# Stick-breaking attention encoder block: staggered norm chains and two heads taken in turn

**Profiler page.** How to read it: one execution, slowest core, us unless ns; L and a number is a source line. 1 busy time by engine, 2 the same in 40 slices (tenths; PEclk the granted TensorE clock), 3 DMA queues, 4 the chain that set the end, 5 groups by cost and what they waited for, 6 DMA issues and landing times.

```text
span 3751.3 us, 62405 instructions; the slowest of 8 cores (3713.9 to 3751.3 us)
## 1 busy us (share of the span) xinstructions
PE 2650.0 (71%) x20848; PEld 1583.5 (42%) x20848; DVE 1975.4 (53%) x2724; ACT 1758.4 (47%) x3211; POOL 122.1 (3%) x69
## 2 busy tenths in 40 slices
PE   1556677887888888888888888850746745756746
PEld 0223344454555555555555555530423423423423
DVE  1334555666677777778778887850222222222222
ACT  2233444555666766667666776751222222222222
POOL 0000000000000000000000000000010010010010
PEclk9667777877888989898979897885868868867877
DMA  4000000000000000000000000148110111010110
GB/s 121 17 26 26 26 21 20 13 26 21 7 27 15 13 21 7 27 1 27 2 27 2 21 7 1 33 94 205 51 65 26 40 65 47 26 58 28 38 65 31
DMA packets 44456, 130.66 MB, mean 35 GB/s; under 512 B 4720, under 2 KB 11120, under 8 KB 44144
## 3 DMA queue, kind: packets, MB, share of 16 engines
q1 hardware_dynamic: 38304, 115.41, 9.5%
q0 software_dynamic: 5840, 11.27, 1.9%
HBM read 125.35 MB, written 12.58 MB: 37 GB/s over the span
## 4 chain that ended last, share of the span: by engine, by line
PE 50%; issue 14%; DVE 13%; ACT 13%; DMA 8%; POOL 1%; DVEq 1%; SPq 0%; ACTq 0%; POOLq 0%
PE B L473 7%; PE B L525 7%; PE B L713 7%; PE B L728 6%; DVE ABF L494 5%; PE B L505 5%; ACT ATS L512 4%; PE B L354 4%; PE B L507 3%; PE B L365 3%; DMA F4b<-w_up 3%; ACT YH L337 2%; DMA SBF<-g_post 2%; DVE GB L660 1%; PE B L343 1%
## 5 line engine op out<-in xcount | busy, mean ns | idle before, releaser
L494 DVE TENSOR_TENSOR_SCAN ABF<-GB,ABF,ONE 128x513 bf16<-128x513 f32 x960 | 1238.3, 1290 | 254.5 <-PE B L507 133.2
L480 ACT ACTIVATE GB<-B 128x512 f32<-128x512 f32 x1088 | 651.5, 599 | 657.8 <-DVE ABF L494 325.1
L505 PE MATMUL B<-CST,ABF 128*128 128x128 bf16 x4352 | 691.2, 238 | 80.7 <-DVE ABF L494 46.2
L512 ACT ACTIVATE ATS<-B 128x512 bf16<-128x512 f32 x1088 | 646.5, 594 | 93.9 <-PE B L507 80.6
L507 PE MATMUL B<-CST,ABF 128*128 128x128 bf16 x4352 | 688.6, 238 | 0.0
L525 PE MATMUL B<-ATS,BIG 128*64 128x128 bf16 x4352 | 476.9, 238 | 188.0 <-ACT ATS L512 184.0
L505 PEld LDWEIGHTS B<-CST,ABF 128*128 128x128 bf16 x4352 | 440.0, 106 | 334.6 <-issue 332.0
L473 PE MATMUL B<-BIG,QTB 64*128 64x512 bf16 x1088 | 474.7, 439 | 26.0 <-ACT GB L480 25.9
L507 PEld LDWEIGHTS B<-CST,ABF 128*128 128x128 bf16 x4352 | 468.0, 108 | 2.0 <-issue 0.6
L525 PEld LDWEIGHTS B<-ATS,BIG 128*64 128x64 bf16 x4352 | 301.7, 117 | 342.6 <-issue 306.9
L720 DVE TENSOR_TENSOR ATS<-UT 128x256 bf16<-128x256 f32 x256 | 108.9, 426 | 361.7 <-ACT UT L718 347.3
(11 more groups left out here) (99 smaller groups left out, 1865.5 us busy)
## 6 DMA issues: line engine op xcount, KB each, us to landing
SBF<-g_post SPq DMA_DIRECT2D x48, 512.0 KB, 3.9
F4a<-xk SPq DMA_DIRECT2D x40, 512.0 KB, 3.7
F4b<-xk SPq DMA_DIRECT2D x40, 512.0 KB, 3.7
F4a<-w_up SPq DMA_DIRECT2D x16, 512.0 KB, 6.5
F4b<-w_up SPq DMA_DIRECT2D x16, 512.0 KB, 6.4
BIG<-w_down POOLq DMA_DIRECT2D x8, 1024.0 KB, 44.6
F4a<-w_in SPq DMA_DIRECT2D x8, 512.0 KB, 4.6
F4b<-w_in SPq DMA_DIRECT2D x8, 512.0 KB, 5.0
```

The lines of the kernel that those rows point to most:

```text
L480: S.op("act", lambda e: e.activation(out=gb[g3][:, 1:513], in_=banks[2 + par][:, :], func=AF.Sigmoid, scale=-0.125), reads=[], writes=["z% ...
L494: S.op("dve", lambda e: e.tensor_tensor_scan(out=sh[par], data0=gb[g3], data1=ONE[:, 0:1].to_broadcast([128, 513]), initial=init, op0=ALU. ...
L505: e.matmul(banks[4 + par][:, j * 128:(j + 1) * 128], lhsT=sh[par][:, j * 128:j * 128 + 128], rhs=ident, start=True, stop=False)
L512: S.op("act", lambda e: e.activation(out=ats[par], in_=banks[4 + par][:, :], func=AF.Copy), reads=[], writes=["atp%d" % par, "ats%d" % par])
```

**Timings so far.**

| what | value |
|---|---|
| time, median of 2 runs (lowest to highest) | 3771.84 us (3740.87 to 3802.8) |
| the profiled execution's own time | 3753.09 us |
| its span (slowest core; all cores) | 3751.3 us (3713.9 to 3751.3) |
| busy over the span | PE 71%, VectorE 53%, ScalarE 47% |
| granted clock, slowest core | 0.811 |
| attention steps (sigmoids, scans, copies of a step) | 1088 |
| 100 to 300 us: busy PE, VectorE, ScalarE; clock | 112.23, 71.16, 55.29 us of 200; 0.72 |
| 500 to 800 us | 231.54, 183.36, 154.51 us of 300; 0.76 |
| 1200 to 2000 us | 691.95, 630.80, 543.34 us of 800; 0.90 |
| 2000 to 2500 us | 429.51, 402.40, 343.93 us of 500; 0.92 |

**Computes.**

```python
hn = rms_norm(h, g_mix_pre)
u, q, k, v = split(hn @ w_in)          # 512 columns each, 8 heads x 64
y_pool = pool_mixer(u, w_pool, pool_scale)
# attention, per head, 128 queries at a time, strictly causal:
z = q @ k.T * 64**-0.5
after = reverse_cumsum(log_sigmoid(-z)) - log_sigmoid(-z)
o = exp(log_sigmoid(z) + after) @ v
y_sb = rms_norm_per_head(o) * g_sb
h = h + rms_norm(concat[y_pool, y_sb] @ w_out)
h = h + rms_norm(sqrelu(rms_norm(h) @ w_up) @ w_down)
h = h + sigmoid(h @ w_gate) * rms_norm(p @ w_ple)
```

**Change tried.** In `proj_kv`, the thunks of the four 128-token blocks of a group are put in another order: block b starts 9 thunks after block b-1 instead of behind its last (16th) one, and where two blocks overlap their thunks alternate. The sum of squares writes its unused output into idle space (`junkA`) rather than into `hn`, the statistics have two sets of columns, and the transposed `hnT` has one name a block instead of one in all. In `attention`, the loops over `hh` and `c` change places, so that steps of the two heads of a pair alternate; a scan takes its start value from the scan two steps back, which wrote the buffer that this scan writes. The number of instructions of each kind stays.

```diff
--- before.py
+++ after.py
@@ -319,23 +319,31 @@
         xcnt = [0]
         step_ctr = [0]
 
+        junkA = SBF[:, 516:1028].bitcast(BF16)
+
         def proj_kv(m):
-            th = []
+            per_block = []
             for bi in range(4):
+                th = []
                 pos = 4 * m + bi
                 xi = xcnt[0] % 2
                 xcnt[0] += 1
                 xt = F4[xi]
                 xn = "f4%d" % xi
+                sset = bi % 2
+                tag = "A%d" % sset
+                ssc = sset
+                c0 = 24 + 4 * sset
                 th.append(lambda xt=xt, xn=xn, pos=pos: S.dma(
                     "sp", xn, [(xt[:, :], xk[pos * 128:(pos + 1) * 128, :])], writes=[xn]))
-                th.append(lambda xt=xt, xn=xn: S.op(
-                    "act", lambda e: e.activation(out=hn, in_=xt[:, :], func=AF.Square, accum_out=ST[:, 0:1]),
-                    reads=[xn], writes=["hn", "ssA"]))
-                th.extend(rstd_thunks(0, 24, 1.0 / D, "A", 2))
-                th.append(lambda xt=xt, xn=xn: S.op(
-                    "act", lambda e: e.activation(out=hn, in_=xt[:, :], func=AF.Copy, scale=ST[:, 24:25]),
-                    reads=[xn, "rA"], writes=["hn"]))
+                th.append(lambda xt=xt, xn=xn, ssc=ssc, tag=tag: S.op(
+                    "act", lambda e: e.activation(out=junkA, in_=xt[:, :], func=AF.Square,
+                                                  accum_out=ST[:, ssc:ssc + 1]),
+                    reads=[xn], writes=["junkA", "ss" + tag]))
+                th.extend(rstd_thunks(ssc, c0, 1.0 / D, tag, 2))
+                th.append(lambda xt=xt, xn=xn, c0=c0, tag=tag: S.op(
+                    "act", lambda e: e.activation(out=hn, in_=xt[:, :], func=AF.Copy, scale=ST[:, c0:c0 + 1]),
+                    reads=[xn, "r" + tag], writes=["hn"]))
 
                 def tr8(e):
                     inst = None
@@ -346,7 +354,7 @@
                 th.append(lambda bi=bi: S.op(
                     "dve", lambda e: e.tensor_copy(out=hnT[:, :, bi * 128:(bi + 1) * 128],
                                                    in_=Bbf[0][:, :].rearrange("p (a t) -> p a t", a=8)),
-                    reads=[], writes=["b0", "hnT"]))
+                    reads=[], writes=["b0", "hnT%d" % bi]))
 
                 def vmm(e, bi=bi):
                     inst = None
@@ -354,10 +362,19 @@
                         inst = e.matmul(banks[1][:, :], lhsT=hnT[:, kc, bi * 128:(bi + 1) * 128],
                                         rhs=WINV[:, kc, 1536:2048], start=(kc == 0), stop=(kc == 7))
                     return inst
-                th.append(lambda vmm=vmm: S.op("pe", vmm, reads=["hnT", "win"], writes=["b1"]))
+                th.append(lambda vmm=vmm, bi=bi: S.op("pe", vmm, reads=["hnT%d" % bi, "win"], writes=["b1"]))
                 th.append(lambda pos=pos, m=m: S.op(
                     "act", lambda e: e.activation(out=V[:, pos, :], in_=banks[1][:, :], func=AF.Copy),
                     reads=[], writes=["b1", "V%d" % m]))
+                per_block.append(th)
+            stagger = 9
+            keyed = []
+            for bi, th in enumerate(per_block):
+                for k, t_ in enumerate(th):
+                    keyed.append((k + bi * stagger, bi, k, t_))
+            keyed.sort(key=lambda z: (z[0], z[1]))
+            out = [z[3] for z in keyed]
+            allT = ["hnT%d" % bi for bi in range(4)]
             for pr in range(4):
                 def kmm(e, pr=pr):
                     inst = None
@@ -365,11 +382,11 @@
                         inst = e.matmul(banks[1][:, :], lhsT=WINV[:, kc, 1024 + pr * 128:1024 + (pr + 1) * 128],
                                         rhs=hnT[:, kc, :], start=(kc == 0), stop=(kc == 7))
                     return inst
-                th.append(lambda kmm=kmm: S.op("pe", kmm, reads=["hnT", "win"], writes=["b1"]))
-                th.append(lambda pr=pr, m=m: S.op(
+                out.append(lambda kmm=kmm: S.op("pe", kmm, reads=allT + ["win"], writes=["b1"]))
+                out.append(lambda pr=pr, m=m: S.op(
                     "dve", lambda e: e.tensor_copy(out=KT[:, pr, m * 512:(m + 1) * 512], in_=banks[1][:, :]),
                     reads=[], writes=["b1", "KT%d" % m]))
-            return th
+            return out
 
         def proj_own(m):
             qp = m % 2
@@ -384,7 +401,7 @@
                                             lhsT=WINV[:, kc, 512 + pr * 128:512 + (pr + 1) * 128],
                                             rhs=hnT[:, kc, 0:128], start=(kc == 0), stop=(kc == 7))
                     return inst
-                S.op("pe", qmm, reads=["hnT", "win"], writes=["b1"])
+                S.op("pe", qmm, reads=["hnT0", "win"], writes=["b1"])
                 S.op("dve", lambda e: e.tensor_copy(out=QTB[:, qp * 512:(qp + 1) * 512], in_=banks[1][:, :]),
                      reads=[], writes=["b1", "QT%d" % qp])
             th.append(t_q)
@@ -399,7 +416,7 @@
                                             lhsT=WINV[:, kc, gi * 128:(gi + 1) * 128],
                                             rhs=hnT[:, kc, 0:144], start=(kc == 0), stop=(kc == 7))
                     return inst
-                S.op("pe", umm, reads=["hnT", "win"], writes=["b1"])
+                S.op("pe", umm, reads=["hnT0", "hnT1", "win"], writes=["b1"])
                 S.op("act", lambda e: e.activation(out=UT[:, rd * 288:(rd + 1) * 288],
                                                    in_=banks[1][:, 0:288], func=AF.Copy),
                      reads=[], writes=["b1", "uT"])
@@ -453,8 +470,8 @@
             nch = 16 - m
             steps = []
             for pr in range(4):
-                for hh in range(2):
-                    for c in range(nch):
+                for c in range(nch):
+                    for hh in range(2):
                         steps.append((pr, hh, c))
             K = len(steps)
             base = step_ctr[0]
@@ -489,8 +506,8 @@
                     init = 1.0
                     rds = ["gb%d" % g3, "one"]
                 else:
-                    init = sh[1 - par][:, 512:513]
-                    rds = ["gb%d" % g3, "one", "sh%d" % (1 - par)]
+                    init = sh[par][:, 512:513]
+                    rds = ["gb%d" % g3, "one", "sh%d" % par]
                 S.op("dve", lambda e: e.tensor_tensor_scan(
                     out=sh[par], data0=gb[g3], data1=ONE[:, 0:1].to_broadcast([128, 513]),
                     initial=init, op0=ALU.mult, op1=ALU.mult),
```

**Predicted.** Attention was taken as bound by VectorE's scans where little background work runs, then by the buffer ring; 3,760 - 110 (scan gap) - 50 (staggered projections) = 3,600 us, range 3,510 to 3,700.

**Effect.** The edit saved 3.7% of the run time.

| | changed kernel | kernel before |
|---|---|---|
| time, median (lowest to highest, runs) | 3620.89 us (3594.61 to 3696.11, 13) | 3749.16 us (3740.72 to 3802.8, 10) |
| ratio, 95% interval | 0.9634 (0.9591 to 0.9677) | 1 |
| span of the profiled execution | 3634.5 us (cores 3581.1 to 3634.5) | 3751.3 us |

By the ratio the change takes 3.7% off, 0.0366 x 3749 = 137 us; the two medians lie 128 us apart. Medians and extremes are of all executions; ratios leave out those in which one die was disturbed (a lower granted clock and a longer time).

A forecast was written before the change was run, and what follows sets the result against it.

The forecast's parts named there:

- the scan's wait for its predecessor: Attention on VectorE: a 0.17 us semaphore gap before each scan, removed by alternating heads; 0.13 us off some 850 steps, about 110 us.
- the overlapping blocks: Projections, mainly in the first groups: staggering cuts VectorE and ScalarE waits in the norm chain; 40 us plus 10 us.
- The mechanism of the scan's wait: Attention on VectorE: each scan waits 0.17 us because it reads its predecessor's last element; alternating heads removes that gap.
- The next limit: Attention, once the gap goes: the buffer cycle holds at 1.33 us a step, before VectorE alone at about 1.21 us.
- the ring through sigmoid, copy, V product and transposes: Attention buffers: a scan's end frees a sigmoid, leading to the buffer three steps on; 2.69 plus 1.29 us per three steps.
- The size of that term: Attention scans: 0.13 us taken off some 850 of the 1,088 steps, about 110 us.
- The strongest way to the other side: Late attention: TensorE sets the pace through projections, the gap becomes a wait for transposes, bunches still stall scans; about 3,740 us.
- The staggered chain: Norm chain of the projections, where VectorE and ScalarE wait in turn: about 40 us for all groups, 10 us for the opening projection.
- the opening: The opening projection, which has no attention beside it: staggering saves 10 us.

**Why the prediction was right in the sum and wrong in the size of its two terms.**

**The outcome.** The kernel takes 3620.89 us against 3749.16, a ratio of 0.9634 or 137 us less; 3,600 us (3,510 to 3,700) was forecast. Two causes make it up, and each was taken away by itself. Dealing out the projection blocks so that they overlap is worth 73 to 78 us: with the blocks of the changed kernel put one behind the other again it took 3681.5 us (ratio 0.983), and the staggered part alone took 3672.5 us (0.9791). The end of the scan's wait for its predecessor is worth about 60 us: with only that wait put back the kernel took 3669.1 us (0.9794). Each of these prices may be some 20 us off; together they come to the 137 us. The separate buffers and names that came along are worth nothing alone (0.9993, 0.9962 to 1.0024). The forecast had 110 us for the wait and 50 us for the overlapping blocks. That the sum came within 21 us is in part luck: one term was some 50 us too large and the other some 25 us too small.

**The mechanism of the scan's wait: right.** The forecast read the gap of 0.17 us before each scan as a semaphore wait on the scan before it, since work that needs nothing of a scan starts 0.08 us before its end. With the heads alternating, such waits go from 294 on the profiled core to 2; with the wait added again they are 275, and the gap is 0.17 us as before. Whatever else the order of heads changes (the rows and columns of TensorE that they use, the buffers) is too small to show: with the wait back the time is that of the old order, 3669.1 against 3672.5 us. The read of the start value isn't the only tie. In the old order a scan that starts from a constant waited too (kernel before, timeline of VectorE), because it overwrites the buffer from which its predecessor read its start value:

```profile
2446.87 1.23 DVE L494 TENSOR_TENSOR_SCAN ABF<-GB,ONE 128x513 bf16<-128x513 f32 x1 [0.17 <-DVE ABF L494]
```

In the new order the start value lies in the buffer that the scan itself overwrites, and both ties are gone.

**The next limit: right.** The forecast took the ring through sigmoid, copy, V product and transposes as the limit behind it, at 1.33 us a step. The changed kernel does three steps in 3.97 us in clean stretches, 1.32 a step, with the rest of the gap now a wait for transposes.

**The size of that term: too large, in two ways.** The forecast took 0.13 us off 850 of 1,088 steps, 110 us, and left the other steps as they were. The kernel with the wait put back and the changed kernel issue the same steps in the same order, so they can be compared step by step (time from one scan's start to the next, median of the eight cores of the profiled executions, summed):

| steps, by their time with the wait put back | number | wait put back | changed |
|---|---|---|---|
| under 1.5 us | 626 | 912 us, 1.46 each | 833 us, 1.33 each |
| 1.5 to 2 us | 150 | 257 us | 266 us |
| 2 us and over | 311 | 1,102 us | 1,130 us |

At the scan's pace a step did lose 0.13 us, as forecast. But there were 626 such steps and not 850, which gives 79 us; the 850 was a guess from a stage that looked bound by VectorE, and 624 could have been counted in the old trace. And the other 461 steps, which the forecast left alone, took 38 us longer. What is left is 41 us in these executions; the ratio's 60 us agree with it within their interval. The kernel before and the one with alternating heads alone show the same: 624 steps lose 85 us, the others gain 36.

What the other steps are bound by is TensorE, with projections between two scans or at its lower granted clock. Behind the first six groups its busy time up to the end of attention is 1,470 us before and 1,472 us in the changed kernel (median of the eight cores), of 1,732 and 1,682 us; what went is idle time, 259 us down to 208. At the lower clock, two scans of the changed kernel (timeline of VectorE; from 2180 to 2200 us the granted clock is 0.50, that is 1.2 GHz, and TensorE is busy for 19.95 of 20 us):

```profile
2185.28 1.29 DVE L511 TENSOR_TENSOR_SCAN ABF<-GB,ABF,ONE 128x513 bf16<-128x513 f32 x1 [0.78 <-ACT GB L497]
2187.35 1.29 DVE L511 TENSOR_TENSOR_SCAN ABF<-GB,ABF,ONE 128x513 bf16<-128x513 f32 x1 [0.78 <-ACT GB L497]
```

The kernel before, at the same clock (2290 to 2310 us):

```profile
2293.13 1.29 DVE L494 TENSOR_TENSOR_SCAN ABF<-GB,ABF,ONE 128x513 bf16<-128x513 f32 x1 [0.78 <-ACT GB L480]
2295.19 1.29 DVE L494 TENSOR_TENSOR_SCAN ABF<-GB,ABF,ONE 128x513 bf16<-128x513 f32 x1 [0.78 <-ACT GB L480]
```

Here TensorE sets a step of 2.07 us in both kernels, and VectorE waits 0.78 us, over four times the gap that was removed. In the last seven groups such stretches add up to 218 to 276 us before, on the eight cores, and 242 to 324 us after (worked out from the granted clock of each 10 us, counting 0.5 as fully low). With the wait put back it is 198 to 358 us, so no run shows that faster scans cost clock.

**The strongest way to the other side: happened in part.** The forecast named as its danger that the gap would turn into a wait for transposes. It did for about half: from the kernel with the wait put back to the changed one, 55.9 us of VectorE's waits for the scan's own end vanish, and its waits for transposes rise from 220.1 to 252.0 us. That is about the size of the 38 us by which the other steps grew.

**The staggered chain: right in kind and place, too small in size.** The forecast gave 40 us to all groups and 10 us to the opening. The first scan starts 11 us earlier (125 against 136 us, median of the eight cores). From there to the end of the first six groups the staggered part alone needs 561 us in place of 617, and nothing is gained behind them but 6 us (1,726 us to the end of attention against 1,732). Busy time of the engines and granted clock over those groups on the profiled core, before and with the staggered part alone (stretch; its length; PE, PE weight loads, VectorE, ScalarE, GpSimd; clock; DMA share; GB/s):

```profile
137.00:756.00 619.00, 428.82 (x3174) 247.48 (x3175) 315.89 (x513) 269.72 (x460) 0.00 (x0) 0.74 0.07 21
```

```profile
125.00:693.00 568.00, 407.37 (x3172) 236.41 (x3172) 313.89 (x512) 267.73 (x458) 0.00 (x0) 0.78 0.07 23
```

The changed kernel with its blocks one behind the other:

```profile
139.00:756.00 617.00, 427.58 (x3161) 246.81 (x3162) 313.00 (x514) 269.74 (x460) 0.00 (x0) 0.74 0.07 21
```

TensorE's idle time falls by 30 us (619 - 428.8 against 568 - 407.4): in a queue served in order, a thunk that waits for its predecessor holds up all attention work behind it, and with two blocks alternating there is other work between the two. The other 21 us are the same matmuls done in less busy time, at a mean granted clock of 0.78 in place of 0.74. The forecast, which read waits only, had no term for that. It goes with the order of the blocks: with them one behind the other and all else changed, the clock over these groups is 0.74 again, and TensorE's busy time 427.6 us.

**What a semaphore costs here.** With the wait a scan stands behind 0.17 us of idle time; without it two scans overlap by about 0.08 us. The Trainium skill, "VectorE: DVE Perf Modes", section "The DRAIN you can't avoid", says of eight tensor copies in a row that a semaphore behind each of them costs nothing extra. For these scans the measurement says otherwise and decides. The forecast went by the rows.

**What stays open.** Alternating heads alone measured 26 us (ratio 0.9931, 0.9894 to 0.9967), less than the 60 us that the wait costs in the changed kernel and less than the 64 us left with the blocks one behind the other (0.983), which differs from it only by the separate buffers and names. At the same granted clock it does save as much: cores with a clock of 0.815 to 0.825 took 3,668 us in the mean, against 3,723 us in the kernel before and 3,663 us with the blocks one behind the other. But its executions got less clock, 0.811 in the mean against 0.819 of the kernel before beside it, and a cause for that wasn't tried.

**What to carry to other kernels.**

A scan that waited by semaphore for its predecessor on its own engine paid 0.17 us each time; look for such chains and let two independent ones alternate. Count in the old trace how many intervals lie at the chain's pace before multiplying, and take something off for the steps that another engine paces: here about half of what the scans gave was lost there. Where background work is dealt into queues that are served in order, put independent work between its dependent links: here it saved the stall and raised the granted clock as well. Names and buffers that drop a dependence gained nothing as long as the order of the queues stayed.

**What the runs showed of the hardware that was not expected.**

Small VectorE operations fitted in the scan's gap for nothing. Before the change, with statistics of 0.14 and 0.20 us between two scans (timeline of VectorE):

```profile
1601.14 1.29 DVE L494 TENSOR_TENSOR_SCAN ABF<-GB,ABF,ONE 128x513 bf16<-128x513 f32 x1
1602.34 0.14 DVE L304 SCALAR_TENSOR_TENSOR ST<-ST 128x1 f32<-128x1 f32 x1
1602.60 1.29 DVE L494 TENSOR_TENSOR_SCAN ABF<-GB,ABF,ONE 128x513 bf16<-128x513 f32 x1
1603.81 0.20 DVE L298 SCALAR_TENSOR_TENSOR ST<-ST 128x1 f32<-128x1 f32 x1
1604.07 1.29 DVE L494 TENSOR_TENSOR_SCAN ABF<-GB,ABF,ONE 128x513 bf16<-128x513 f32 x1
```

From scan to scan it is 1.46 and 1.47 us, as with nothing between. In the changed kernel:

```profile
1720.35 1.29 DVE L511 TENSOR_TENSOR_SCAN ABF<-GB,ABF,ONE 128x513 bf16<-128x513 f32 x1 [2.10 <-PE B L524]
1721.55 0.20 DVE L298 SCALAR_TENSOR_TENSOR ST<-ST 128x1 f32<-128x1 f32 x1
1721.66 2.46 DVE L511 TENSOR_TENSOR_SCAN ABF<-GB,ABF,ONE 128x513 bf16<-128x513 f32 x2
```

Here it is 1.31 us from scan to scan with the small operation between them, against 1.20 us from the start of the first to the start of the second in the pair that follows (2.46 us for both together), so the small operation now costs about 0.1 us of its own.

The other surprise is the clock's share: the same matmuls of the first six groups took 429 us of busy time at a mean granted clock of 0.74, and 407 us at 0.78, where TensorE stood idle for 161 us in place of 190.
